# Six weight products of a block's first half: plain f32 products written as three products of rounded operands, the splitting shared by three engines

### What does this kernel compute?

```python
def first_block(x, mem, ...):
    h = rms_norm(x, attn_norm[l])
    proj = h @ w_in[l]                       # 256 x 1024 by 1024 x 2816
    q_da, k_da, v_da, rw_cols, q_mem = jnp.split(proj, [c1, c2, c3, c4], axis=-1)
    o_da = diff_attention(q_da, k_da, v_da, positions, ...)
    o_rw = rwkv7_time_mix(rw_cols, ...)
    mem_n = rms_norm(mem, mem_norm[l])
    o_mem = memory_attention(q_mem, mem_n, w_mem_kv[l], ...)
    x = x + jnp.concatenate([o_da, o_rw, o_mem], axis=-1) @ w_out[l]
    xn = rms_norm(x, ffn_norm[l])
    return x + hierarchical_moe(xn, ...)
```

### Which lines change?

The six loads `rw1` to `v_da` are split as in the second mixers. ScalarE rounds each quarter of a load into one of four new buffers `w1_hi`; the rest of a quarter is formed by VectorE (10 quarters) or GpSimd (14 quarters). A buffer is filled anew when TensorE has done that quarter of the load before. The tokens are split out of the transposes' banks, by ScalarE (`h_hi`) and VectorE (`h_lo`), in place of VectorE's `hT`. TensorE goes through a load quarter by quarter, and the small products move to between quarters.

```diff
+SPLIT1 = ["rw1", "rw0", "q_mem", "q_da", "k_da", "v_da"]
...
+        h_hi, h_lo = (stack1.enter_context(nc.sbuf_tensor(n, [P, KD, S], F32R))[:, :, :] for n in ("h_hi", "h_lo"))
+        w1_hi = [stack1.enter_context(nc.sbuf_tensor(f"w1_hi{c}", [P, SLOT // 4], F32R))[:, :] for c in range(4)]
...
+        FIRST_V = [(name, c) for name, c in first if c == 0 or c == 2 and name not in ("q_da", "k_da")]
...
# TensorE
             split_channels / split_tokens, for the first mixers x_lo, x_hi = h_lo, h_hi:
+                            e.matmul(o, wh[:, j, cols_], x_lo[:, k, :], start=k == 0 and b % 2 == 0, stop=False)
+                            e.matmul(o, wh[:, j, cols_], x_hi[:, k, :], start=False, stop=False)
+                            t = e.matmul(o, wl[:, j, cols_], x_hi[:, k, :], start=False, stop=k == KD - 1 and b % 2 == 1)
...
-            project_channels("rw1", hT, 0, turned="hT")
-            project_channels("rw1", hT, 2)
+            split_channels("rw1", x_of="hT")
             e.wait_ge(normed.sem, normed.at("mem"))
             turn_rows("memT", mem, KD)
...
+            split_channels("rw0", 1, lora_products)
+            split_tokens("q_mem", [("q_mem", i) for i in range(NT)])
+            split_tokens("q_da", [("q_da", i) for i in range(NT)], None, kk_sums)
             ... bonus ...
             turn_rows("qmT", q_mem, 2)
+            split_tokens("k_da", [("k_da", i) for i in range(NT)], None, turn_operands, 1)
             turn_rows("qT", q_da, 4)
             gram("C")
             gram("D")
+            split_tokens("v_da", [("v_da", i) for i in range(NT)], None, keys_and_first_gram, 1)
...
# ScalarE
+            def split_first(name, *cs):
+                for c in cs:
+                    if c == 0:
+                        e.wait_ge(load.sem(name), load.value(name))
+                    if name in ahead and c < 3:
+                        e.wait_ge(first_used.sem, first_used.at((ahead[name], c)))
+                    elif name in ahead:
+                        e.wait_ge(*released[ahead[name]])
+                    src, hi, _ = chunk_of(name, c)
+                    e.activation(hi, src, ACT.Copy).then_inc(first_hi.sem, first_hi.give((name, c)))
+            def h_part(k):
+                f = read(bank[("hT", k)])
+                for j in range(2):
+                    t = e.activation(h_hi[:, k + j, :], f.ap[:, j * S:(j + 1) * S], ACT.Copy,
+                                     scale=C("attn_norm", k + j, k + j + 1))
+                t.then_inc(h_parted.sem, h_parted.give(k))
...
+            for c in range(4):
+                if c == 0:
+                    h_part(0)
+                    split_first("rw1", 0)
+                else:
+                    split_first("rw1", c)
+                    h_part(2 * c)
...
# VectorE
-                    tt(hT[:, 4 * h:4 * h + 4, i * P:(i + 1) * P], f.ap.rearrange("p (d s) -> p d s", d=4),
+                tt(lo, src, f32(hi), ALU.subtract).then_inc(first_lo_v.sem, first_lo_v.give((name, c)))
...
+            h_rest(0)
+            split_first("rw1", 0)
+            h_rest(2)
+            h_rest(4)
+            split_first("rw1", 2)
+            h_rest(6)
...
             da_bias(0)
+            split_first("rw0", 0)
             da_bias(2)
...
             ts(sg, sg, 0.5, ALU.mult, 0.5, ALU.add).then_inc(rv.sem, rv.give("sg"))
+            split_first("rw0", 2)
+            split_first("q_mem", 0)
...
             t.then_inc(rv.sem, rv.give("kk"))
+            split_first("q_mem", 2)
...
             t.then_inc(rv.sem, rv.give("bonus_in"))
+            split_first("q_da", 0)
...
             tt(beta, fl(aa), e_neg, ALU.mult).then_inc(rv.sem, rv.give("operands"))
+            split_first("k_da", 0)
             head_scale("q_mem", q_mem, 8)
...
             gram("C")
+            split_first("v_da", 0)
             head_sums("k_da", 16)
             gram("D")
+            split_first("v_da", 2)
             head_scale("k_da", k_da, 16)
...
# GpSimd
+            split_first("rw1", 1, 3)
             power("mem", nstat[:, 42:44], nstat[:, 40:42])
             ... distances ...
+            split_first("rw0", 1, 3)
+            split_first("q_mem", 1, 3)
+            split_first("q_da", 1, 2, 3)
             power("q_mem", nstat[:, 12:20], nstat[:, 4:12])
+            split_first("k_da", 1, 2, 3)
             power("q_da", nstat[:, 20:36], nstat[:, 4:20])
+            split_first("v_da", 1)
             power("k_da", nstat[:, 20:36], nstat[:, 4:20])
+            split_first("v_da", 3)
```

More of the change, by code:

```diff
@@ L335, in build @@
         stack1 = ExitStack()
-        size = 32820
+        size = 32824
         arena = Arena(stack1.enter_context(nc.sbuf_tensor("mixers_1", [P, size], F32)), size)
+        h_hi, h_lo = (stack1.enter_context(nc.sbuf_tensor(n, [P, KD, S], F32R))[:, :, :] for n in ("h_hi", "h_lo"))
+        w1_hi = [stack1.enter_context(nc.sbuf_tensor(f"w1_hi{c}", [P, SLOT // 4], F32R))[:, :] for c in range(4)]
         params = arena.get(plen)
@@ L369, in build @@
         k_da = mem[:, 1, :].rearrange("p (a b) -> p a b", a=NT)
-        hT = arena.get(KD, S)
+        early_soft = arena.get(4, S)
         qT, kT = arena.get(4, S), arena.get(4, S)
@@ L412, in build @@
         pTs = [[arena.get(2, P) for _ in range(2)] for _ in range(2)]
-        m_soft = [hT[:, 2 * half:2 * half + 2, :] for half in range(2)]
+        m_soft = [early_soft[:, 2 * half:2 * half + 2, :] for half in range(2)]
         m_pTs = [[x[:, k, :].rearrange("p (j q) -> p j q", j=2) for k in range(2)] for x in (q_mem, lora_sg)]
@@ L564, in chunk_of, with tokens_of @@
         def chunk_of(name, c):
-            n = 2 * (280 if name == "vg" else 512)
+            n = 2 * {"vg": 280, "q_mem": 256}.get(name, 512)
             at = load.place[name] * SLOT + c * n
-            return ring[:, at:at + n], w_hi[c][:, 0:n], ring_rest[:, at:at + n]
+            return ring[:, at:at + n], (w1_hi if name in SPLIT1 else w_hi)[c][:, 0:n], ring_rest[:, at:at + n]
+        def tokens_of(name):
+            return (h_lo, h_hi) if name in SPLIT1 else (x2_lo, x2_hi)
+        first = [(name, c) for name in SPLIT1 for c in range(4)]
+        FIRST_V = [(name, c) for name, c in first if c == 0 or c == 2 and name not in ("q_da", "k_da")]
+        first_hi, first_used = Signals(sem("first_hi"), first), Signals(sem("first_used"), [x for x in first if x[1] < 3])
+        first_lo_v = Signals(sem("first_lo_vector"), FIRST_V)
+        first_lo_g = Signals(sem("first_lo_pool"), [x for x in first if x not in FIRST_V])
+        h_parted = Signals(sem("h_parted"), range(0, KD, 2))
         stack2.close()
@@ L669, in project_tokens @@
                 released[name] = (f.full, f.filled)
[L671 to L685, removed]
-            def split_chunk(name, c):
-                e.wait_ge(split_lo.sem, split_lo.at((name, c)))
+            def split_chunk(name, c):
+                if name not in SPLIT1:
+                    e.wait_ge(split_lo.sem, split_lo.at((name, c)))
+                elif (name, c) in FIRST_V:
+                    e.wait_ge(first_lo_v.sem, first_lo_v.at((name, c)))
+                else:
+                    e.wait_ge(first_lo_g.sem, first_lo_g.at((name, c)))
                 _, hi, lo = chunk_of(name, c)
@@ L693, in used_chunk, with split_tokens @@
             def used_chunk(name, c, t):
-                if c < 3:
+                if c < 3 and name in SPLIT1:
+                    t.then_inc(first_used.sem, first_used.give((name, c)))
+                elif c < 3:
                     t.then_inc(split_used.sem, split_used.give((name, c)))
-            def split_tokens(name, keys, x_of=None, between=None):
+            def split_tokens(name, keys, x_of=None, between=None, quarter=0):
+                x_lo, x_hi = tokens_of(name)
                 fills = [claim(key) for key in keys]
                 for c in range(4):
-                    if c == 1 and between:
+                    if c == quarter + 1 and between:
                         between()
@@ L709, in split_tokens @@
                             k = 2 * c + j
-                            e.matmul(o, x2_lo[:, k, rows], wh[:, j, :], start=k == 0, stop=False)
-                            e.matmul(o, x2_hi[:, k, rows], wh[:, j, :], start=False, stop=False)
-                            t = e.matmul(o, x2_hi[:, k, rows], wl[:, j, :], start=False, stop=k == KD - 1)
+                            e.matmul(o, x_lo[:, k, rows], wh[:, j, :], start=k == 0, stop=False)
+                            e.matmul(o, x_hi[:, k, rows], wh[:, j, :], start=False, stop=False)
+                            t = e.matmul(o, x_hi[:, k, rows], wl[:, j, :], start=False, stop=k == KD - 1)
                         if c == 3:
@@ L733, in split_tokens_by_tile, with split_channels @@
                 released[name] = (f.full, f.filled)
-            def split_channels(name, quarter=None, between=None):
+            def split_channels(name, quarter=None, between=None, x_of=None):
```

(131 more changed lines are left out.)

### What did one profiled run look like?

How to read it: one execution, slowest core, us unless ns; L and a number is a source line. 1 busy time by engine, 2 the same in 40 slices (tenths; PEclk the granted TensorE clock), 3 DMA queues, 4 the chain that set the end, 5 groups by cost and what they waited for, 6 DMA issues and landing times.

```text
span 974.0 us, 12407 instructions
## 1 busy us (share of the span) xinstructions
PE 922.7 (95%) x5076; PEld 563.6 (58%) x5076; DVE 459.3 (47%) x983; ACT 250.7 (26%) x482; POOL 40.8 (4%) x39
## 2 busy tenths in 40 slices
PE   6999998998999999987999999999997999999995
PEld 5855667645444344337998866668886444444332
DVE  4454567635222222227488857855656222322224
ACT  2321234211000000016346564444442000000002
POOL 1002320100000000000000000000000000000000
PEclk9999999998999999999999999999998999999999
DMA  9353600376999999995662333334679999999993
GB/s 370 105 205 131 259 1 1 129 316 281 428 427 427 428 427 425 428 426 199 241 258 108 130 131 130 123 137 173 216 300 429 426 428 427 425 428 428 427 427 150
DMA packets 21071, 276.45 MB, mean 284 GB/s; under 512 B 2448, under 2 KB 2704, under 8 KB 3856
## 3 DMA queue, kind: packets, MB, share of 16 engines
q1 hardware_dynamic: 21008, 275.57, 69.1%
HBM read 274.51 MB, written 1.05 MB: 283 GB/s over the span
## 4 chain that ended last, share of the span: by engine, by line
PE 81%; DMA 9%; DVE 7%; ACT 1%; issue 1%; POOL 0%; POOLq 0%; SPq 0%; DVEq 0%; ACTq 0%
PE bank L1187 19%; PE bank L1203 9%; PE bank L667 6%; PE bank L710 4%; PE bank L712 4%; PE bank L711 4%; DMA weight_ring<-in_w_dn 3%; DMA more_slots<-in_w_dn 3%; PE bank L682 3%; PE bank L1389 3%; PE bank L1044 2%; PE bank L1158 2%; PE bank L745 2%; PE bank L746 2%; PE bank L747 2%; PE bank L1160 2%
## 5 line engine op out<-in xcount | busy, mean ns | idle before, releaser
L1187 PE MATMUL bank<-more_slots,experts 128*64 128x512 f32 x688 | 152.4, 593 | 0.2 <-DVE experts L1976 0.2
L1976 DVE TENSOR_TENSOR weight_rest<-weight_ring,w_hi 128x1024 fp32r<-128x1024 f32 (+1 forms) x72 | 83.8, 1193 | 51.1 <-ACT w_hi L1784 50.7
L1187 PEld LDWEIGHTS bank<-more_slots,experts 128*64 128x64 f32 x688 | 49.7, 137 | 93.9 <-issue 93.3
L1976 DVE TENSOR_TENSOR resid<-resid,bank 128x512 f32<-128x512 f32 x72 | 45.1, 682 | 82.5 <-PE bank L1224 73.7
L1784 ACT ACTIVATE w_hi<-weight_ring 128x1024 fp32r<-128x1024 f32 (+1 forms) x72 | 71.8, 1034 | 41.9 <-DMA weight_ring<-in_w_in 21.2
L1738 ACT ACTIVATE yg_hi<-bank 128x512 fp32r<-128x512 f32 x32 | 17.4, 594 | 251.9 <-PE bank L1203 251.9
L1203 PE MATMUL bank<-more_slots,experts 128*64 128x512 f32 x352 | 78.4, 595 | 1.1 <-DMA more_slots<-in_w_dn 1.1
L1984 DVE SCALAR_TENSOR_TENSOR experts<-experts,bank 128x512 f32<-128x512 f32 x32 | 22.9, 716 | 115.9 <-issue 64.4
L1187 PE MATMUL bank<-weight_ring,experts 128*64 128x512 f32 x336 | 75.2, 595 | 0.2 <-DVE experts L1976 0.2
L1976 DVE TENSOR_TENSOR yg_lo<-bank,yg_hi 128x512 fp32r<-128x512 f32 x32 | 20.6, 686 | 112.3 <-ACT yg_hi L1738 112.3
L710 PE MATMUL bank<-w_hi,x_lo 128*128 128x512 f32 (+1 forms) x176 | 69.0, 392 | 0.7 <-DVE x_lo L1984 0.7
(11 more groups left out here) (365 smaller groups left out, 1451.7 us busy)
## 6 DMA issues: line engine op xcount, KB each, us to landing
more_slots<-in_w_gu SPq DMA_DIRECT2D x43, 2048.0 KB, 20.3
more_slots<-in_w_dn SPq DMA_DIRECT2D x22, 2048.0 KB, 25.7
weight_ring<-in_w_gu SPq DMA_DIRECT2D x21, 2048.0 KB, 20.8
weight_ring<-in_w_dn SPq DMA_DIRECT2D x10, 2048.0 KB, 22.8
weight_ring<-in_w_mg SPq DMA_DIRECT2D x8, 2048.0 KB, 8.0
weight_ring<-in_w_in SPq DMA_DIRECT2D x6, 2048.0 KB, 9.5
weight_ring<-in_w_in_a SPq DMA_DIRECT2D x5, 2048.0 KB, 7.5
weight_ring<-in_w_out SPq DMA_DIRECT2D x4, 2048.0 KB, 7.7
```

The source lines that it names most:

```text
L1187: t = e.matmul(f.ap[H64[y], :], xg[:, 4 * h + d, 64 * y:64 * y + 64], w[:, y, d, :], start=h == 0 and d == 0, stop=h == 1 and d == 3)
L1976: return e.tensor_tensor(o, a, b, op)
```

### How fast was the old version?

| | |
|---|---|
| time, median of 3 runs | 973.95 us (973.87 to 979.82) |
| the profiled execution | 975.92 us, span 974.0 us |
| TensorE (PE) busy, share of the span | 922.7 us, 95% |
| VectorE (DVE), ScalarE (ACT), GpSimd (POOL) busy | 459.3, 250.7, 40.8 us |
| granted TensorE clock, mean | 0.989 |

### What did the forecast say?

TensorE was taken to bound the changed stretch, 12 to 118 us. Products were to save about 15 us and stalls to cost 10 to 11, leaving some 4: 970 us, with a range of 961 to 979.

### What happened to the run time?

Slower: a run takes 1.2% more time than it did.

The changed kernel takes 986.97 us (median of 4 runs, 984.92 to 988.10), the kernel before 975.26 us beside it: a ratio of 1.0117, with a 95% interval of 1.0091 to 1.0143. It is slower by about 12 us. The profiled execution took 987.64 us, with a span of 985.7 us against 974.0.

A forecast was written before the change was run, and what follows sets the result against it.

The forecast's parts named there:

- the bound: From 12 to 118 us TensorE waits for nothing and bounds the kernel; what it saves there moves everything behind.
- the products: TensorE's split loads get shorter: about 2.8 us off each attention load, 3 off rw1 and rw0, 1.4 off q_mem; about 15 us.
- the sum of the stalls: New TensorE waits for late quarters and operands in the split loads, together 10 to 11 us.
- The first quarter of rw1: At rw1's start: begins 2 us later, since it can't begin as the weights land.
- v_da's first quarter: At v_da's start: waits behind the copies of gram C, 2 us.
- rw0's first quarter and the low-rank products: At rw0's start and the low-rank products: TensorE waits 2 to 3 us.
- q_mem's third quarter: In the q_mem load: stands behind VectorE's kk chain, 2 us.
- The turning of q_mem: At q_mem's transposes: waits behind VectorE's operands, 2 us.
- The rival that was priced too low: GpSimd and VectorE slow each other while both subtract; VectorE's chains stretch some 10 us more, 981 us; slower by over 1%: 0.13.

### Why was the prediction wrong?

**The main cause, which the prediction had only as the way in which the change could turn out slower.** The forecast was 970 us, the kernel took 986.97. GpSimd's 14 subtractions and VectorE's operations with two inputs in SBUF, the memory on the chip, keep each other waiting for whole instructions. With GpSimd's subtractions cut to 16 columns and all else left in place the kernel takes 968.94 us instead of 986.97, and VectorE is busy for 47.6 us instead of 63.9 from the memory's norm to the scaling of k_da, with the same operations. The Trainium skill, SBUF — State Buffer, section "Who interferes with whom", says of VectorE operations with two inputs in that memory and of GpSimd's that read it that the second to start fully blocks until the first is done. The trace agrees: VectorE's multiplications, 0.69 us alone, end about 0.55 us after GpSimd's subtraction of 2.4 us does, a subtraction of GpSimd's that starts 0.2 us after one of VectorE's takes 3.28 us, the reciprocal with one input is not held up (3.34 us in either case), and a fast multiplication of 128x512 by a number, 0.43 us alone, takes 2.62 us beside GpSimd, as that section has it for the operations with a two-port mode.

**What was right: the bound and the products.** The prediction said that TensorE bounds this stretch and that what it gains or loses there moves the end. The first load behind the split ones, `mem_kv`, came 10.6 us later at TensorE, and the span grew by 11.7. It said that the products save about 15 us (its terms add up to 15.8). With GpSimd's subtractions cut, `mem_kv` starts at 96.06 us (row cut at 100 us):

```profile
96.06 4.13 PE L684 MATMUL bank<-weight_ring,mixers 128*128 128x512 f32 x9
```

With waits taken off, TensorE's work from the end of its first transposes to that point takes 93.2 us before (105.12 - 11.24 - 0.71) and 78.9 us with GpSimd's subtractions cut (96.06 - 11.73 - 5.48): 14.3 us saved. In both kernels rw1 starts slowly, which costs about 2 us in each, so this hardly touches the difference.

**The step that failed: the sum of the stalls.** Forecast were 10 to 11 us; the new waits are 17.4 (18.1 less the 0.7 that stood before). The first quarter of rw1 started 2.1 us later (2 forecast), and v_da's first quarter cost 1.75 (2): these were sized well, and stay (2.2 and 1.75 us of waiting) without GpSimd's subtractions. rw0's first quarter and the low-rank products cost 3.3 (2 to 3) and q_mem's third quarter 1.8 (2), but this agreement is luck: the forecast put them down to the order of the work, and with GpSimd's subtractions cut they cost nothing and 0.9 us. The turning of q_mem (its transposes on TensorE) cost 5.7 where 2 were forecast, since its chain was priced with VectorE's undisturbed durations, and four multiplications in it took 8.0 us instead of 2.75; and q_da's first quarter (0.5), the turning of k_da (1.9) and the gram step (0.3) were not listed. With GpSimd out of the way all waits add up to 5.5 us, less than the forecast.

**The term that was missing: the clock.** The granted clock is the share of its full speed that TensorE is let run at. The forecast has no term for it, but it falls behind some of the waits. Stretches of PE in the changed kernel (window, length, PE busy, instructions, granted clock, DMA share, GB/s):

```profile
36.40:38.20 1.80, 0.07 (x1) 1.00 0.01 5
38.20:46.00 7.80, 7.74 (x31) 0.56 0.01 2
62.00:72.00 10.00, 10.00 (x41) 1.00 0.30 128
72.20:77.80 5.60, 0.00 (x0) 0.86 1.01 374
78.50:83.00 4.50, 4.50 (x14) 0.50 0.01 4
83.50:86.40 2.90, 2.90 (x15) 1.00 0.00 0
```

At 0.50, which is 1.2 of 2.4 GHz, the instructions of a triple (the three products that stand for one) start 0.43 us apart instead of 0.23. TensorE's work up to `mem_kv` takes 86.4 us in the changed kernel (115.73 - 11.21 - 18.09), 7.6 us more than the 78.9 of the same number of products with GpSimd's subtractions cut. So the sum is: products -14.3, waits +17.4, clock +7.6, together +10.7; the trace has +10.6. With GpSimd's subtractions cut most of the waits are gone and the granted clock of this part is 0.98 instead of 0.90. That the clock loss hangs on the waits is read from these rows; no run filled the waits with other work to test it.

**The rival that was priced too low.** The prediction named the two engines slowing each other, gave 10 us of stretched chains for it and 981 us, and a chance of 0.13 to a slower result by over 1%. VectorE's chains stretched by 16.3 us, and the lower clock came on top. The trace of before had shown it already: two operations of VectorE beside GpSimd's multiplications took 1566 ns each where others of 128x512 took 691. Groups by form before, 0 to 150 us:

```profile
L1976 DVE TENSOR_TENSOR mixers<-mixers 128x512 f32<-128x512 f32 x12 | 8.0, 691 | 7.1 <-ACT mixers L1592 6.8
...
L1976 DVE TENSOR_TENSOR mixers<-consts,mixers 128x512 f32<-128x512 f32 x2 | 3.1, 1566 | 1.2 <-POOL mixers L2857 1.2
```

**The order of the work was not it.** With the 10 subtractions of VectorE cut and GpSimd's kept, the kernel still takes 981.53 us. With TensorE's turning of q_mem put behind half of k_da it takes 991.09 us, since k_da's own first rest stands behind the same chain. With all 24 subtractions on VectorE it takes 973.62 us: the slower engine's help costs more than doing its share.

### What carries over to other kernels?

A second engine is worth its help only if it doesn't take the first one's way to memory: work with two inputs in memory handed from VectorE to GpSimd came at 2.4 us instead of 1.2 and held VectorE up for 16 us in all. Price a chain with the durations that its operations have beside the new neighbour, if the trace has such a place, and look for rows of one form whose mean is far off the others. A wait that is taken off by moving one consumer comes back if the next one stands behind the same queue; and a TensorE that has waited may also run slower behind the wait.

### What did the hardware show beyond that?

A wait of 1.8 us (36.5 to 38.3) was followed by a granted clock of 0.56 over the next 7.8 us (0.50 from 39.5 to 45) in the changed kernel, after a shorter wait of 1.5 us some 6 us before it; a wait of 1.79 us (64.7 to 66.5) with all subtractions on VectorE was followed by 1.00 (window, length, PE busy, instructions, granted clock, DMA share, GB/s):

```profile
66.50:72.00 5.50, 5.49 (x26) 1.00 0.71 301
```

The length of a single wait doesn't tell whether the clock falls. Nor does the record of the clock show every slow stretch: with all subtractions on VectorE rw1's first instructions (15.1 to 19.6 us) start 0.21 us apart and the later ones 0.12, with a granted clock of 1.00 on record for both. And VectorE's busy time counts the time in which it is held up: it rose from 47.6 to 63.9 us for the same work.
